# PEER gates: the spread written out and stored by token tile, the last tile's store in four portions beside the expert block's first fetches

### What does this kernel compute?

```python
def peer_ffn(h, w_query, sub_keys, expert_u, expert_v):
...
    idx = jnp.take_along_axis(cand_i, pos, axis=-1).reshape(t_count, PEER_HEADS * PEER_TOPK)
    gate = jax.nn.softmax(top_s, axis=-1).reshape(t_count, PEER_HEADS * PEER_TOPK).astype(h.dtype)
...
    def block(args):
        tb, ib, gb = args
        act = jax.nn.gelu(jnp.einsum('pkd,pd->pk', expert_u[ib], tb), approximate=False) * gb
        return jnp.einsum('pk,pkd->pd', act, expert_v[ib])
```

### What was edited?

- The spread's loop is written out for every eight tokens where it was a hardware loop over sixteen, and `is_first` is made ahead of `is_second`.
- The gates lie in DRAM as [token tile, second key, first key, token], where they were [first key, second key, token]. A store writes one unbroken stretch for each partition, and the fetch of a group reads a piece of 128 tokens (512 bytes) per tile and partition.
- The last tile is stored by ScalarE's queue in four portions, each of 32 first keys, with a semaphore each, ahead of the split of h. The spread no longer waits for them.
- The expert block waits for the portions where it reads them or writes over the stage: the stage of the odd tiles is laid behind the buffers that the first fetches use. In the narrow block the buffers of u, v and the parts of v are halved for this.
- Semaphores of two weight streams now share their names (not shown).

```diff
--- before.py
+++ after.py
...
@@ -1730,102 +1729,114 @@
         number4 = numbers[:].rearrange("p (q n) a -> p q n a", q=1).broadcast_to([P, SET // 2, P, 2])
...
         def by_token(marks):
             return marks.rearrange("p q n a -> p q a n")
         with nc.Block() as block:
             @block.vector
             def _(dve):
...
+                def marks(row, t0):
+                    return keys[:, row, t0:t0 + SET].rearrange("p (q n a) -> p q n a", n=1, a=2).broadcast_to([P, SET // 2, P, 2])
                 dve.tensor_copy(numbers[:], C("iota").rearrange("p (n a) -> p n a", a=1).broadcast_to([P, P, 2]))
                 dve.tensor_copy(keys[:], selT[:, 0:2, :]).then_inc(ready.h, 1)
                 dve.wait_ge(ready.h, ready.at(1))
...
+                for n in range(ALL):
+                    x, t0 = n % 2, n * SET
+                    if n >= 2:
+                        dve.wait_ge(widened.h, widened.at(n - 1))
+                    dve.tensor_tensor(is_first[:, x], number4, marks(0, t0), ALU.is_equal).then_inc(first.h, 1)
+                    if n >= 2:
+                        dve.wait_ge(gated.h, gated.at(n - 1))
+                    dve.tensor_tensor(is_second[:, x], number4, marks(1, t0), ALU.is_equal).then_inc(second.h, 1)
+                    dve.wait_ge(second.h, second.at(n + 1))
+                    if n >= 2:
+                        dve.wait_ge(joined.h, joined.at(2 * n - 2))
+                    gate = selT[:, 2, t0:t0 + SET].rearrange("p (q a n) -> p q a n", n=1, a=2).broadcast_to([P, SET // 2, 2, P])
+                    dve.tensor_tensor(B[:, x].rearrange("p (q a) n -> p q a n", a=2), by_token(is_second[:, x]), gate, ALU.mult).then_inc(gated.h, 1)
                 terms.vector(dve)
             @block.tensor
             def _(pe):
...
+                for n in range(ALL):
+                    x = n % 2
+                    for b in range(2):
+                        if b == 0:
+                            pe.wait_ge(widened.h, widened.at(n + 1))
+                            pe.wait_ge(gated.h, gated.at(n + 1))
+                        if n >= 2:
+                            pe.wait_ge(taken.h, taken.at(2 * n + b - 3))
                         for a in range(4):
...
+                            m = pe.matmul(ps[:, 2 * x + b, a * P:a * P + P], B[:, x, 4 * b + a], A[:, x, 4 * b + a], start=True, stop=True)
                         m.then_inc(joined.h, 1)
             @block.scalar
             def _(act):
...
+                def widen(n):
+                    act.wait_ge(first.h, first.at(n + 1))
+                    if n >= 2:
+                        act.wait_ge(joined.h, joined.at(2 * n - 2))
+                    act.activation(A[:, n % 2].rearrange("p (q a) n -> p q a n", a=2), by_token(is_first[:, n % 2]), ACT.Copy).then_inc(widened.h, 1)
+                def take(n, b):
+                    tile, at = n // PER, (n % PER) * SET + 4 * b
+                    act.wait_ge(joined.h, joined.at(2 * n + b + 1))
+                    act.activation(stage[tile % 2][:, :, at:at + 4], ps[:, 2 * (n % 2) + b, :].rearrange("p (t n) -> p n t", t=4), ACT.Copy).then_inc(taken.h, 1)
+                widen(0)
+                widen(1)
+                for n in range(ALL):
+                    tile = n // PER
+                    if n % PER == 0 and tile >= 2:
                         act.wait_ge(written[tile % 2].h, written[tile % 2].at(DMA_DONE * (tile // 2)))
...
+                    take(n, 0)
+                    take(n, 1)
+                    if n + 2 < ALL:
+                        widen(n + 2)
+                act.wait_ge(taken.h, taken.at(2 * ALL))
+                last.write(act, gates, stage[(tiles - 1) % 2])
                 act.wait_ge(written[0].h, written[0].at(DMA_DONE * (tiles // 2)))
                 terms.scalar(act)
             @block.sync
             def _(sp):
...
+                for tile in range(tiles - 1):
+                    sp.wait_ge(taken.h, taken.at(2 * PER * (tile + 1)))
+                    sp.dma_start(gates[tile], stage[tile % 2][:]).then_inc(written[tile % 2].h, DMA_DONE)
+                for tile in range(max(0, tiles - 3), tiles - 1):
+                    sp.wait_ge(written[tile % 2].h, written[tile % 2].at(DMA_DONE * (tile // 2 + 1)))
...
+class LastTile:
+    PARTS = 4
+    ROWS = NK // PARTS
+    def __init__(self, k, tiles):
+        self.tile = tiles - 1
+        self.landed = [k.sig(f"sc_last{n}") for n in range(self.PARTS)]
+    def write(self, eng, gates, stage):
+        for n in range(self.PARTS):
+            rows = slice(n * self.ROWS, (n + 1) * self.ROWS)
+            eng.dma_start(gates[self.tile, :, rows], stage[:, rows]).then_inc(self.landed[n].h, DMA_DONE)
+    def wait(self, eng, *parts):
+        for n in parts:
+            eng.wait_ge(self.landed[n].h, self.landed[n].at(DMA_DONE))
...
 class TwoTerms:
...
@@ -1868,10 +1879,10 @@
     LAST = N_SUPER - 1
     with ExitStack() as ctx:
         ub = k.sb(ctx, "u_stream", [4, DC, P])
+        act = k.sb(ctx, "acts", [2, T])
+        gb = k.sb(ctx, "g_stream", [4, T])
         vb = k.sb(ctx, "v_stream", [2, D])
         vs = k.sb(ctx, "v_parts", [4, 2, D], F32R)
-        gb = k.sb(ctx, "g_stream", [4, T])
-        act = k.sb(ctx, "acts", [2, T])
         aparts = k.sb(ctx, "act_parts", [8, 2, T], F32R)
         pd = k.banks(ctx, 4, "pd")
         po = k.banks(ctx, 4, "po")
@@ -1886,7 +1897,7 @@
                 def get_g(s, j, first):
                     if not first:
                         sp.wait_ge(gated.h, s * 4 + gated.at(j - 3))
-                    sp.dma_start(gb[:, j], gates[bass.ds(s * 4 + j, 1)].rearrange("a p t -> (a p) t")).then_inc(g_in[j].h, DMA_DONE)
+                    sp.dma_start(gb[:, j].rearrange("p (a t) -> p a t", t=P), gates[:, :, bass.ds(s * 4 + j, 1)].rearrange("a p i t -> p a (i t)")).then_inc(g_in[j].h, DMA_DONE)
                 def get_v(s, j, first):
                     if not first:
@@ -1903,10 +1914,12 @@
                 for j in range(4):
                     get_u(0, j, True)
                 for j in range(4):
+                    get_u(1, j, False)
+                last.wait(sp, 0)
+                for j in range(4):
                     get_g(0, j, True)
-                for j in range(4):
-                    get_u(1, j, False)
                 period(0, True)
+                last.wait(sp, 1, 2, 3)
                 with sp.Fori(0, 14) as i:
                     period(i * 2 + 1)
                     period(i * 2 + 2)
@@ -1998,6 +2011,8 @@
                 for j in range(4):
                     squash(0, j, True)
                     high_u(1, j)
+                    if j == 0:
+                        last.wait(sc, 1, 2, 3)
                     high_a(0, 0, j, True)
                 period(0, 1, True)
                 with sc.Fori(0, 14) as i:
...
@@ -2094,33 +2109,62 @@
     g_in = [k.sig(f"px_g_in{n}") for n in range(RAW)]
     TURNS = NK // TURN
     with ExitStack() as ctx:
...
+        HALF = RAW // 2
+        u0 = k.sb(ctx, "u_stream", [HALF, DC, P])
         act = k.sb(ctx, "acts", [RING, T])
+        vs0 = k.sb(ctx, "v_parts", [RING // 2, 2, D], F32R)
+        v0 = k.sb(ctx, "v_stream", [HALF, D])
+        vs1 = k.sb(ctx, "v_parts", [RING // 2, 2, D], F32R)
+        u1 = k.sb(ctx, "u_stream", [HALF, DC, P])
+        v1 = k.sb(ctx, "v_stream", [HALF, D])
+        def ub(j):
+            return (u0, u1)[j // HALF][:, j % HALF]
+        def vb(j):
+            return (v0, v1)[j // HALF][:, j % HALF]
+        def vs(j, w):
+            return (vs0, vs1)[j // 2][:, j % 2, w]
         aparts, gb = spare
...
+        sums = v0[:, 0:2]
         pd = k.banks(ctx, 4, "pd")
         po = k.banks(ctx, 4, "po")
         with nc.Block() as block:
             @block.sync
             def _(sp):
...
+                def get_u(n, j):
+                    sp.dma_start(ub(j), u[bass.ds(n + j, 1)].rearrange("a p c e -> p (a c) e")).then_inc(u_in[j].h, DMA_DONE)
+                def get_g(n, j):
+                    sp.dma_start(gb[:, j].rearrange("p (a t) -> p a t", t=P), gates[:, :, bass.ds(n + j, 1)].rearrange("a p i t -> p a (i t)")).then_inc(g_in[j].h, DMA_DONE)
+                def get_v(n, j):
+                    sp.dma_start(vb(j), v[bass.ds(n + j, 1)].rearrange("a p d -> (a p) d")).then_inc(v_in[j].h, DMA_DONE)
+                for j in range(HALF):
+                    get_u(0, j)
+                last.wait(sp, 0)
+                for j in range(HALF):
+                    get_g(0, j)
+                    get_v(0, j)
+                for j in range(HALF, RAW):
+                    get_g(0, j)
+                last.wait(sp, 1, 2)
+                for j in range(HALF, RAW):
+                    get_u(0, j)
+                last.wait(sp, 3)
+                for j in range(HALF, RAW):
+                    get_v(0, j)
                 with sp.Fori(1, TURNS) as i:
                     for j in range(RAW):
...
+                        n = i * TURN
```

(81 more changed lines are left out.)

12 lines of the change are left out of this document (1 added, 11 removed).

### Where does the old version spend its time?

One profiled execution on the slowest core, in us unless ns is written; L12 is line 12 of the kernel. 1 busy time (PEld: TensorE's weight loads), 2 busy tenths in 40 slices (PEclk: granted clock), 3 DMA queues, 4 the chain that ended last, 5 costly groups with the idle time before them and its releaser, 6 DMA issues. The chain is left out here.

```text
span 4538.3 us, 58330 instructions
## 1 busy us (share of the span) xinstructions
PE 3652.0 (80%) x19637; PEld 2640.8 (58%) x19637; DVE 2230.0 (49%) x4378; ACT 1566.0 (35%) x2639; POOL 168.9 (4%) x344
## 2 busy tenths in 40 slices
PE   5977977968699999998796689998368667777776
PEld 3747965447588888886565579997236322222223
DVE  3634643899566666665358778884441100000001
ACT  3433432128444444443241666663121111011111
POOL 0006610000000000000000000000000000000000
PEclk8988988979899999999897899999659788788878
DMA  4230021516644454443201499994212499999996
GB/s 161 73 132 13 13 96 52 210 45 199 217 175 182 185 185 175 168 173 126 98 20 65 126 362 312 312 312 140 116 38 84 189 428 427 427 427 428 427 428 273
DMA packets 331813, 909.64 MB, mean 200 GB/s; under 512 B 46592, under 2 KB 167168, under 8 KB 306176
## 3 DMA queue, kind: packets, MB, share of 16 engines
q1 hardware_dynamic: 331648, 907.42, 52.9%
HBM read 854.38 MB, written 52.95 MB: 200 GB/s over the span
## 5 line engine op out<-in xcount | busy, mean ns | idle before, releaser
L1929 PE MATMUL pd<-h_parts,u_parts 128*128 128x512 f32 x2048 | 471.3, 390 | 37.5 <-DVE u_parts L2015 37.5
L1942 PE MATMUL po<-act_parts,v_parts 128*128 128x512 f32 x2048 | 483.6, 393 | 10.3 <-DVE v_parts L2020 3.7
L1929 PEld LDWEIGHTS pd<-h_parts,u_parts 128*128 128x128 f32 x2048 | 385.6, 188 | 118.1 <-DVE u_parts L2015 37.7
L1942 PEld LDWEIGHTS po<-act_parts,v_parts 128*128 128x128 f32 x2048 | 383.6, 189 | 105.4 <-DVE v_parts L2020 22.4
L3053 PE MATMUL pb<-moe_ring,moe_xs 128*32 128x512 f32 x2048 | 334.4, 759 | 137.1 <-DMA moe_ring<-in_moe_gu 119.3
L3104 DVE TENSOR_TENSOR moe_hidden<-moe_silu,pg 128x512 f32<-128x512 f32 x16 | 11.0, 688 | 659.6 <-PE pg L3042 533.1
L2133 PE MATMUL pd<-h_parts,u_parts 128*128 128x256 f32 x2048 | 268.2, 284 | 38.6 <-DVE u_parts L2212 38.6
L2133 PEld LDWEIGHTS pd<-h_parts,u_parts 128*128 128x128 f32 x2048 | 264.6, 192 | 50.3 <-DVE u_parts L2212 39.2
L2143 PE MATMUL po<-v_parts,act_parts 128*128 128x512 f32 x1024 | 260.0, 398 | 0.9 <-DVE act_parts L2228 0.9
L395 PE MATMUL ps<-h_terms,w_terms 128*128 128x512 f32 x960 | 225.1, 398 | 40.6 <-DVE w_terms L408 40.6
L3069 PE MATMUL pd<-moe_ring,moe_hidden 128*32 128x512 f32 x1024 | 167.4, 790 | 100.6 <-DMA moe_ring<-in_moe_down 87.9
(11 more groups left out here) (472 smaller groups left out, 5846.8 us busy)
## 6 DMA issues: line engine op xcount, KB each, us to landing
moe_ring<-in_moe_gu SPq DMA_DIRECT2D x128, 2048.0 KB, 26.3
u_stream<-in_peer_u SPq DMA_DIRECT2D x256, 512.0 KB, 6.0
v_stream<-in_peer_v SPq DMA_DIRECT2D x256, 512.0 KB, 4.3
moe_ring<-in_moe_down SPq DMA_DIRECT2D x64, 2048.0 KB, 26.2
ada_ring<-in_ada_w SPq DMA_DIRECT2D x24, 2048.0 KB, 13.4
g_stream<-peer_gates SPq DMA_DIRECT2D x128, 256.0 KB, 5.9
peer_gates<-gate_stage_even SPq DMA_DIRECT2D x3, 8192.0 KB, 30.3
peer_gates<-gate_stage_odd SPq DMA_DIRECT2D x3, 8192.0 KB, 30.3
```

What stands on the lines that cost most here:

```text
L1929: m = pe.matmul(pd[:, j, 0:T], us[:, j, w, c], h[:, w, c], start=(c + w == 0), stop=(c == DC - 1 and w == 1))
L1942: m = pe.matmul(po[:, (c + b) % 4, 0:T], vs[:, j, w, (c + b) * P:(c + b) * P + P], aparts[:, 4 * half + j, w], start=(j + w == 0), stop=(j ...
```

### How fast was the old version?

| | us |
|---|---|
| median of 3 runs | 4542.0 (4536.93 to 4542.59) |
| span of the profiled execution | 4538.3 |
| TensorE matmul busy | 3652.0 (80%) |
| TensorE weight load busy | 2640.8 (58%) |
| VectorE busy | 2230.0 (49%) |
| ScalarE busy | 1566.0 (35%) |

### What was expected?

The prediction took one transfer, the last tile's store that the first expert fetch waits for, to bound the kernel at the change. 17 + 18 - 1 = 34 us off 4542 gave 4508 us, between 4492 and 4530.

### Faster or slower?

Change in run time: -0.3%.

| | before | after |
|---|---|---|
| median of 6 runs each, us | 4541.38 | 4526.34 |
| span of the profiled execution, us | 4538.3 | 4525.4 |

The ratio is 0.997, 95% interval 0.9959 to 0.9982: about 15 us (0.3%) faster, where 34 us were forecast.

What follows compares the result with a forecast made beforehand.

Steps and rivals of the forecast that it cites:

- 17 in the wide expert block: Wide block's start: first expert matmul about 1166.5 instead of 1188.3 us, a gain of 22, less 5 for ScalarE's wait.
- 18 in the narrow one: Narrow block's start: first matmul about 2602 instead of 2625.2 us, 23 less; waits for portions cost some 5.
- The loop: Spread loop ahead of the expert block, paced by VectorE: written out, counted as nothing, 3 us either way.
- The issues: Wide block's start: ScalarE issues four stores first, so the fetch goes out about 1158.5 us, some 1.5 later.
- The first fetch: Wide block: from the first expert fetch's issue to first matmul, 8 us estimated beside the store, 6.0 before.
- The waits for the portions: ScalarE waits for all four portions in the wide block, 5 us; later four u tiles in the narrow, some 5.
- The finer fetches: Narrow loop: gate fetches read in 512-byte pieces, with small room left at DMA share 0.91; 1 us off.
- the strongest rival: Finer gate reads make the narrow loop DMA-bound: 0.5 us in each of 128 steps, 64 us, 4572; slower had 0.04.

### Why the prediction had the direction right and the size wrong

The change made the kernel about 15 us faster, 4541.4 to 4526.3 us. The prediction said 34 us, as 17 in the wide expert block, 18 in the narrow one and 1 off. What was measured is mainly the sum of three effects, each tried in a run of its own. "The store" is here the last store of each layer's gates, of 8 MB, which the change lets run beside the first fetches of the expert block:

| part | us | shown by |
|---|---|---|
| stores in unbroken stretches (layout by tile) | -17.4 | the kernel before with the layout alone: 4521.3 us, ratio 0.9962 |
| is_first ahead of is_second | +11.2 | the whole change with the old order: 4514.9 us, ratio 0.9951 |
| last store beside the first fetches | -5.5 | the whole change with the wait put back: 4531.5 us, ratio 0.9988 |
| the rest: written-out loop and portions | about -4 | what is left of -15.7, of which the loop is -1.8 |

The us are differences between traces, taken over the stages from the first mark of each spread (the loop that builds the gates) to the second product of the wide block and to the end of the narrow one. Over these the whole change gains 15.7 us. The parts depend on what they are tried with: the layout was worth 17.4 us alone and 21.0 when it was taken out of the whole change, and the order of the marks cost 11.2 us in the written-out loop and 28.4 in the hardware loop.

**The main cause.** The gain is the layout's: it let 8 MB land in about 21 to 23 us instead of 30.3, and the layout alone, at 17.4 us, brings as much as the whole change. The overlap, on which the prediction put all of its gain, brings 5.5 us beyond that, and the new order of two marks on VectorE takes 11.2 back. The layout changed both the length of the pieces and their distance in DRAM, and which of the two counts was not tried. So the prediction had the direction right in part for a cause that it did not price.

**Where the 34 us went.** From the issue of the store to the first expert matmul the prediction had 15.0 us in the wide block and 13.7 in the narrow one; it took 22.7 and 22.1, which is 16.2 us more. The spreads, which it priced at nothing, took 9.4 us more. Against this, the later costs in the two blocks, which it priced at 11 us, came to 4.1.

Point by point:

**The loop: "Written out it has the same three operations per eight tokens, so I count nothing for it, 3 us either way."** This step failed. The operations are the same, but their order isn't, and VectorE paces this loop with over 98% of its time busy. For eight tokens it marks the first keys (`is_first`) and the second keys (`is_second`) and multiplies `is_second` by the gate. In the old order, `is_first` stood between `is_second` and the product that reads it, and covered the wait. In the new order the product started 0.72 us behind the mark instead of 0.60, so eight tokens took 2.46 us instead of 2.34, and the two spreads 157.96 and 79.15 us instead of 151.76 and 75.98: 9.4 us more. With the order alone put back the period was 2.34 and the kernel took 4514.9 us. The diff shows the swap plainly; the prediction read the row of the busy share and not the distance between starts. The Trainium skill (VectorE: DVE Perf Modes, section The DRAIN you can't avoid) reports that a chain of eight copies took the same time with a semaphore behind each copy as with one behind the last. Here, where the next operation waits for the semaphore of the one just ahead, that cost 0.12 us each time, and 0.33 in a hardware loop; the measurement decides.

**The issues: the fetch "some 1.5 us later than now, since ScalarE issues four stores first".** Right in kind, half in size: the split of h started 3.3 us behind the first issue, and with only one of the four issues left 0.6. That is 1.8 us more than was counted in the wide block.

**The first fetch: "Issue to first matmul was 6.0 us", and "beside the store I estimate 8".** This was the largest miss: 13.6 us in the wide block and 15.4 in the narrow one. The first u tile landed 11.2 us behind its issue in the wide block (13.1 in the narrow one) while the store was running, 3.6 with the store waited for, and 3.5 with three quarters of the store taken away. A fetch that starts beside a store gets a part of DMA engines that are already full: the share was 1.01 and the rate 426 GB/s in the 8 us ahead of the fetch. The Trainium skill (DMA: Bandwidth & Descriptors, section Issuing engines are not separate DMA queues) says that transfers issued by different engines run on the same 16 DMA engines and interleave; the 11.2 us beside 3.5 agree with it. Overlapping moved much of the wait from the store to the fetch: the bytes are the same, and only their order changed.

**The waits for the portions: 5 us off in the wide block, "some 5" in the narrow one.** Too much, and nothing came to wait for a portion. In the wide block the last one had landed at 1182.0 us, and ScalarE came to its wait behind its first GELU, at 1188.9 us or later. In the narrow block the portions that the later u tiles wait for had landed at 2604.2 us, and those tiles were issued at 2615.3. What ran late were the gates, which in the wide block are now fetched behind a second group of u tiles: VectorE waited 7.0 us for them. TensorE still had work, and from its first matmul to that of the second product it took 31.6 us instead of 30.7. The same stretch of the narrow block took 12.7 us instead of 10.0. That these costs were smaller than forecast made up for part of the other misses.

**The finer fetches: 1 us off, and as the strongest rival a narrow loop bound by DMA, 4572 us.** The step held and the rival did not come. In 100 us of the narrow loop TensorE was busy all the time, at a DMA share of 0.93 instead of 0.91, and from the first second product to the block's end it took 479.7 us instead of 479.2.

**What the sum left out.** It priced the gain as overlap and never asked what the layout does to the store's own time. It let store and fetches together run at 392 GB/s, a rate read in the narrow block, while the store before moved 285 GB/s at a full DMA share. With the new layout alone and the wait kept, the first fetch of either block came 21.2 us behind the store's issue instead of 30.8, 9.6 us sooner. And against a store that takes 21 us, an overlap has less left to hide.

**The overlap needs the layout.** With the old layout and everything else of the change, the kernel took 4544.1 us, slower than the kernel before, which took 4538.3 beside it. The issue of the four portions in 512-byte pieces held ScalarE for 20.6 us, and the split of h, on which the block's start depends, waited behind it. The first portion's issue took 0.4 us and the three behind it 5.5 to 7.3 each. So this holds for four portions issued by ScalarE; fewer portions, or another engine, were not tried.

### What carries over to other kernels?

Before counting on hiding a transfer, ask why it is slow: a store in short pieces that fills the DMA engines at 285 GB/s gained more here from being made shorter (408 GB/s in unbroken stretches, 17.4 us) than from being overlapped (5.5 us), since what is overlapped with it shares full engines. On an engine that paces a loop, read the distance between starts and not the busy share, and keep an independent operation between a producer and its reader: two swapped lines cost 11 us here. Count what the issue of several large transfers in a row costs the engine that issues them, when its next work is on the path.

### What did the runs show of the hardware that was not expected?

- Issuing a store in portions is not free for the engine that does it. 8 MB in four portions took ScalarE's queue 3.2 us in unbroken stretches and 20.6 us in pieces of 512 bytes; the first portion's issue took 0.4 us in both, as one issue of all 8 MB did in the kernel before.
- SyncE's issues take longer beside a running store, too: four issues of u tiles took 4.4 us in either block beside it, and 1.8 us in the wide block of the kernel before, where the store had landed.
- The same swap of two independent operations cost 0.12 us a turn in written-out code and 0.33 us in a hardware loop, where two register instructions ahead of the reader ran in the gap (0.24 us from the end of the mark to the start of the product, in the median of 96 turns).
